# Exponents of the SSD decays as one product, exponentials in PSUM, and two output operations on GpSimd, in a mixer layer on eight cores

## The diff under test

- The exponent of a unit is one product after the mask: its left operand holds the source side of the exponent for a chunk (24 rows: three bf16 parts for each of 4 heads, and ones and marks for the target side), its right operand the target side, 512 columns wide. Both carry the exponent in three bf16 parts instead of two.
- For this, ScalarE's bias is gone. The sums are laid out by VectorE (`ssd_cum`: one memset and four copies more for each direction pair), turned by 4 transposes per 4 chunks ahead of the convolution, copied by ScalarE, and split and masked by VectorE between the convolution's diagonal tiles (`ssd_exponents`, `ssd_targets`, with columns of a small new input, `rows`).
- One ACTIVATE takes the exponentials of a whole bank, from PSUM to the same PSUM bank; VectorE reads them there. A bank of exponents (two of them) is free once VectorE has multiplied it, where before it was free after the exponentials.
- The sum of the two directions and the gating with silu(z) go to GpSimd for all chunks but the last, behind its weighting of x; the weight loads that stand after it in GpSimd's program come later by that. The tile `T_t1` has two buffers.

```diff
--- before.py
+++ after.py
@@ -128,6 +128,18 @@
                            (ident, d1F, triF, d1B, triB, d2F, d2B, ones, tri2, (triF - 1) * 30000.0, (triB - 1) * 30000.0)], axis=1)
 
 
+def host_rows():
+
+
+
+    r = np.arange(128) % 32
+    i, h = (r % 12) // 4, r % 4
+    src, tgt = (r < 12), (r >= 12) & (r < 24)
+    out = [-1.0 * (i >= 1), -1.0 * (i >= 2), src, tgt]
+    out += [tgt & (h == b) for b in range(4)] + [src & (h == b) for b in range(4)]
+    return np.stack([np.asarray(o, np.float32) for o in out], axis=1)
+
+
 def program(table):
     nc = bass.Bass("TRN2", target_bir_lowering=False)
 
...
@@ -172,7 +185,7 @@
             "row": "bcT", "af": "afT", "dtp": "dt_raw", "q": "qT", "k": "kT", "kt": "kit", "vr": "rs",
             "gate": "gate_e", "d1": "Ek", "cF": "cF", "cB": "comb", "kv": "Sg", "po": "og",
             "ot": "oT", "xc": "pad", "cv": "xc", "xt0": "xtok0", "xt1": "xtok1", "bt": "btok", "cum": "cumS", "cb": "CB",
-            "rec": "Srec", "str": "Sst", "bb": "eL", "yin": "yadd", "byf": "t1", "byb": "t2",
+            "rec": "Srec", "str": "Sst", "bb": "scr", "xr": "xr", "yin": "yadd", "byf": "t1", "byb": "t2",
             "bz": "zs", "yta": "yT0", "ytb": "yT1", "yo0": "yst0", "yo1": "yst1"})
 
         A = Room(sb, 0, SB_BYTES)
...
@@ -252,6 +265,8 @@
         dskH = bcT[:, 88:92].bitcast(BF16)
         dskL = bcT[:, 92:100]
         snwT = bcT[:, 100:108]
+        part1, part2, as_src, as_tgt = (bcT[:, 108 + n:109 + n] for n in range(4))
+        tgt_of, src_of = ([bcT[:, o + b:o + b + 1] for b in range(4)] for o in (112, 116))
         REF = 64
         D1b = [cstb[:, 128:256], cstb[:, 384:512]]
         TRIb = [cstb[:, 256:384], cstb[:, 512:640]]
...
@@ -346,11 +360,24 @@
                 assert MA.off <= o_set[1]
                 MA.off = o_front + 8 * 1024
                 self.CB = c3(128, F32)
-                self.T_t1 = MA.take(512, F32)
                 spare = MM if is2d else MA
+                self.T_t1 = [MA.take(512, F32)]
                 self.T_t2 = spare.take(512, F32)
                 self.ssacc = (MA if is2d else MM).take(2 * NCK, F32, 256)
+                self.T_t1.append(MM.take(512, F32) if is2d else self.T_t2)
+                if is2d:
+                    MM.off = MM_ph + 9216
                 self.dskD = spare.take(2 * 4 * 128, BF16).rearrange("p (n j f) -> p n j f", n=2, j=4)
+
+                self.sums = view(sb, MA.base + o_front, NCK * 128, F32).rearrange("p (c q r) -> p c q r", c=NCK, q=4)
+                self.sumsT = view(sb, MM.base + MM_ph + (5120 if is2d else 7168), NCK * 128, F32)
+                self.e_src = self.afT
+                if is2d:
+                    self.e_tgt = [MM.take(512, BF16) for _ in range(3)] + [MA.take(512, BF16) for _ in range(3)]
+                    self.e_tgt += [cst[:, 128 + 256 * n:384 + 256 * n].bitcast(BF16) for n in range(2)]
+                else:
+                    MA.off = o_front + 20480
+                    self.e_tgt = [MA.take(512, BF16) for _ in range(4)]
 
                 MA.off = o_set[1]
                 self.yT = MA.take(8 * NT, BF16).rearrange("p (j t) -> p j t", j=8)
@@ -690,6 +717,13 @@
                 if g > 0:
                     ssd_cum(M, g)
                     ssd_project(M, g, [(j, tl) for j in range(6) for tl in range(NTL)])
+                e.wait_ge(*at("sums", w, g, 1))
+                for c4 in range(NCK // 4):
+                    bk = begin("xr", w, g, c4)
+                    for cc in range(4):
+                        ins = e.transpose(bk[:, cc * 128:(cc + 1) * 128],
+                                          M.sums[:, c4 * 4 + cc].rearrange("p q r -> p (q r)"), identF)
+                    ins.then_inc(*inc("f_xr", w, g, c4))
                 for j in range(6):
                     e.wait_ge(*at("pad", w, g, j, NTL - 1))
                     e.wait_ge(*at("diag", w, g, j))
@@ -729,16 +763,11 @@
 
                 def st_A(u):
                     c, d, half = u
-                    c0 = d * 16 + 8 * g + 4 * half
                     bb = begin("bb", w, g, u, bank=M.units.index(u) % 2)
                     e.matmul(bb.rearrange("p (h t) -> p h t", h=4), identB, negm[d], start=True, stop=False)
-                    for h4 in range(4):
-                        o_ = bb[:, h4 * 128:(h4 + 1) * 128]
-                        e.matmul(o_, M.dtah[:, c, c0 + h4:c0 + h4 + 1].to_broadcast([128, 128]), TRIb[d],
-                                 start=False, stop=False)
-                        ins = e.matmul(o_, M.dtal[:, c, c0 + h4:c0 + h4 + 1].to_broadcast([128, 128]), TRIb[d],
-                                       start=False, stop=(h4 == 3))
-                    ins.then_inc(*inc("f_bb", w, g, u))
+                    q = 2 * d + half
+                    e.matmul(bb, M.e_src[32 * q:32 * q + 24, c * 128:(c + 1) * 128], M.e_tgt[c][32 * q:32 * q + 24, :],
+                             start=False, stop=True).then_inc(*inc("f_bb", w, g, u))
 
                 def from_states(c):
                     gc = slice(c * 128, (c + 1) * 128)
@@ -771,6 +800,7 @@
                                                M.B_tok[:, c, :], start=True, stop=True)
                             ins.then_inc(*inc("f_rec", w, g, si, d, i))
 
+                e.wait_ge(*at("e_tgt", w, g, NCK // 4 - 1))
                 st_A(M.units[0])
                 st_A(M.units[1])
                 for ui, u in enumerate(M.units):
...
@@ -1000,6 +1030,9 @@
                 if g > 0:
                     ssd_cum(M, g)
                     ssd_pad(M, g, [(j, tl) for j in range(6) for tl in range(NTL)])
+                for c4 in range(NCK // 4):
+                    e.wait_ge(*at("f_xr", w, g, c4))
+                    e.copy(M.sumsT[:, c4 * 512:(c4 + 1) * 512], banks.of("xr", w, g, c4)).then_inc(*inc("xr", w, g, c4))
                 for j in range(6):
                     ci = M.conv_channel(g, j)
                     for tl in range(NTL):
@@ -1020,13 +1053,8 @@
                 def exps(ui, u):
                     c, d, half = u
                     e.wait_ge(*at("f_bb", w, g, u))
-                    if ui >= 2:
-                        e.wait_ge(*at("scr", w, g, M.units[ui - 2]))
-                    for h4 in range(4):
-                        hh = half * 4 + h4
-                        ins = e.activation(M.T_eL[ui % 2][:, h4, :], banks.of("bb", w, g, u)[:, h4 * 128:(h4 + 1) * 128],
-                                           AF.Exp, bias=M.SM[:, d, 0, c, hh:hh + 1])
-                    ins.then_inc(*inc("eL", w, g, u))
+                    bb = banks.of("bb", w, g, u)
+                    e.activation(bb, bb, AF.Exp).then_inc(*inc("eL", w, g, u))
 
                 def store_states(i):
                     for si, d, c, on in M.steps(i):
@@ -1034,13 +1062,13 @@
                             e.wait_ge(*at("f_str", w, g, d, c))
                             e.copy(M.Sstore[d][:, c, :], banks.of("str", w, g, d, c)).then_inc(*inc("Sst", w, g, d, c))
 
-                for ui in range(len(M.units) + 4):
+                for ui in range(len(M.units) + 5):
                     if ui < len(M.units):
                         exps(ui, M.units[ui])
                     if ui < M.nstep:
                         store_states(ui)
-                    for c in M.at_slot(ui, 4):
-                        e.wait_ge(*at("yz", w, g, c))
+                    for c in M.at_slot(ui, 5):
+                        e.wait_ge(*at("yz" if c < NCK - 1 else "yzl", w, g, c))
                         if c > 0:
                             e.wait_ge(*at("ssq", w, g, c - 1))
                         o = g * NCK + c
@@ -1314,14 +1342,50 @@
 
             def ssd_cum(M, g):
                 n8 = M.NCK * 8
+                e.memset(M.sums, 0.0).then_inc(*inc("sums", M.w, g, 0))
+                e.wait_ge(*at("sums", M.w, g, 0))
+                e.wait_ge(*at("lndt", M.w))
+                part3 = lambda a: a.unsqueeze(2).to_broadcast([128, M.NCK, 3, 4])
                 for d in range(2):
                     cl = slice(d * 16 + 8 * g, d * 16 + 8 * g + 8)
+                    cum = f8(banks.of("cum", M.w, g, d)[:, 0:n8])
                     e.wait_ge(*at("f_cum", M.w, g, d))
-                    e.wait_ge(*at("lndt", M.w))
-                    e.scalar_tensor_tensor(M.SM[:, d, 0], f8(banks.of("cum", M.w, g, d)[:, 0:n8]), -1.0, M.dta[:, :, cl],
-                                           ALU.mult, ALU.add).then_inc(*inc("ncum", M.w, g, d))
+                    for half in range(2):
+                        e.tensor_copy(M.sums[:, :, 2 * d + half, 12:24].rearrange("p c (i h) -> p c i h", i=3),
+                                      part3(cum[:, :, 4 * half:4 * half + 4]))
+                    e.scalar_tensor_tensor(M.SM[:, d, 0], cum, -1.0, M.dta[:, :, cl], ALU.mult, ALU.add) \
+                        .then_inc(*inc("ncum", M.w, g, d))
+                    e.wait_ge(*at("ncum", M.w, g, d))
+                    for half in range(2):
```

(91 more changed lines are left out.)

## The program it belongs to

```python
def _ssd_scan(x, dt, a, bm, cm, h0):
    # x (b,l,h,p), dt (b,l,h), a (h,), bm/cm (b,l,h,n), chunks of CHUNK tokens
    cum = jnp.cumsum(dt * a, axis=2)
    causal = jnp.tril(jnp.ones((CHUNK, CHUNK), bool))[None, None, :, :, None]
    seg = cum[:, :, :, None, :] - cum[:, :, None, :, :]
    decay_ts = jnp.exp(jnp.where(causal, seg, -jnp.inf))
    scores = jnp.einsum('bcthn,bcshn->bctsh', cm, bm) * decay_ts * dt[:, :, None, :, :]
    y_intra = jnp.einsum('bctsh,bcshp->bcthp', scores, x)
    w_end = jnp.exp(cum[:, :, -1:, :] - cum) * dt
    chunk_state = jnp.einsum('bcsh,bcshn,bcshp->bchpn', w_end, bm, x)
    chunk_decay = jnp.exp(cum[:, :, -1, :])
    ...   # scan: state = state * chunk_decay + chunk_state
    y_inter = jnp.einsum('bcthn,bchpn->bcthp', cm, prev) * jnp.exp(cum)[..., None]
    return (y_intra + y_inter).reshape(b, l, h, p), final

# in the mixer, with both directions:
xbc = jax.nn.silu(_dwconv_grid(xbc, lw['conv_w'], lw['conv_b'], rows))
y = y_f + flip(y_b) + xs.astype(f32) * lw['d_skip'].astype(f32)[:, None]
y = _rmsnorm(y.reshape(b, l, SSD_INNER).astype(h.dtype) * jax.nn.silu(z), lw['ssd_norm_w'])
```

## Where the time went without the edit

| | |
|---|---|
| time, median of 3 runs | 1619.45 us (1614.5 to 1791.91) |
| profiled execution | 1617.26 us |
| its span on the slowest core (core 7) | 1615.7 us |
| the 8 cores | 1605.3 to 1615.7 us, granted clock 0.956 to 0.965 |
| TensorE busy | 1409.0 us (87%) |
| VectorE busy | 661.7 us (41%) |
| ScalarE busy | 647.3 us (40%) |
| GpSimd busy | 205.3 us (13%) |
| chain that ended last | PE 70%, DVE 10%, ACT 7%, issue 7%, DMA 4% |
| unit loops, context | about 583 to 619 and 645 to 682 us of the span |
| unit loops, latents | about 966 to 1041 and 1107 to 1181 us |

### Profiler output for the unedited kernel

One profiled execution on the slowest core, in us unless ns is written; L12 is line 12 of the kernel. 1 busy time (PEld: TensorE's weight loads), 2 busy tenths in 40 slices (PEclk: granted clock), 3 DMA queues, 4 the chain that ended last, 5 costly groups with the idle time before them and its releaser, 6 DMA issues.

```text
span 1615.7 us, 25691 instructions; the slowest of 8 cores (1605.3 to 1615.7 us)
## 1 busy us (share of the span) xinstructions
PE 1409.0 (87%) x8866; PEld 735.8 (46%) x8866; DVE 661.7 (41%) x1311; ACT 647.3 (40%) x1460; POOL 205.3 (13%) x202
## 2 busy tenths in 40 slices
PE   3689999999977888698888997798668999999997
PEld 3344444444434454444444445445443444444444
DVE  2411112111466564756665328715855221221124
ACT  2811111100666465536776146536737111111035
POOL 1110111110112120211111102004000000000000
PEclk9799999999988999899999999999988999999998
DMA  9939766695476861353333512010404333334503
GB/s 227 150 40 126 104 92 91 82 114 54 46 89 84 126 105 27 51 66 47 47 47 53 73 32 41 2 27 1 54 1 53 50 51 49 43 33 49 54 1 157
DMA packets 186706, 106.61 MB, mean 66 GB/s; under 512 B 77629, under 2 KB 183382, under 8 KB 186582
## 3 DMA queue, kind: packets, MB, share of 16 engines
q0 software_dynamic: 172320, 85.24, 42.3%
q1 hardware_dynamic: 14262, 19.73, 3.8%
HBM read 179.70 MB, written 10.49 MB: 118 GB/s over the span
## 4 chain that ended last, share of the span: by engine, by line
PE 70%; DVE 10%; ACT 7%; issue 7%; DMA 4%; SPq 1%; POOL 1%; DVEq 0%; ACTq 0%; POOLq 0%
PE PS L491 64%; DVE SB L1366 2%; DMA SB<-ffn_w_in 2%; ACT SB L1027 2%; DMA SB<-xin 2%; DVE SB L1377 2%; DVE SB L1405 1%; PE PS L507 1%; PE PS L761 1%; DMA y<-SB 1%; DVE SB L1159 1%; DVE SB L1281 1%; SPq L1640 1%; POOL SB L1567 1%; ACT SB L961 1%
## 5 line engine op out<-in xcount | busy, mean ns | idle before, releaser
L491 PE MATMUL PS<-SB 128*128 128x512 bf16 (+4 forms) x6140 | 1161.9, 348 | 60.1 <-DVE SB L1425 14.5
L491 PEld LDWEIGHTS PS<-SB 128*128 128x128 bf16 x6140 | 540.9, 100 | 654.1 <-issue 102.0
L1172 DVE TENSOR_TENSOR SB<-SB,PS 128x512 bf16<-128x512 f32 x132 | 90.5, 687 | 371.8 <-PE PS L491 363.4
L919 ACT ACTIVATE SB<-PS 128x512 f32<-128x512 f32 x132 | 78.5, 597 | 376.6 <-PE PS L491 376.5
L1165 DVE SCALAR_TENSOR_TENSOR SB<-PS,SB 128x512 f32<-128x512 f32 x96 | 71.7, 751 | 212.8 <-PE PS L491 212.8
L1027 ACT ACTIVATE SB<-PS,SB 128x128 f32<-128x128 f32 x384 | 108.4, 374 | 29.3 <-DVE SB L1405 25.5
L893 ACT ACTIVATE SB<-SB 128x512 bf16<-128x512 f32 x96 | 53.3, 618 | 160.9 <-DVE SB L1165 160.9
L1540 POOL DMA_DIRECT2D SB<-ffn_w_in x44 | 38.7, 885 | 466.5 <-PE PS L491 364.2
L1405 DVE TENSOR_TENSOR SB<-SB 128x512 bf16<-128x512 f32 x96 | 66.8, 706 | 20.8 <-ACT SB L1027 20.0
L1159 DVE TENSOR_TENSOR SB<-SB 128x512 f32<-128x512 f32 x96 | 60.8, 687 | 28.0 <-ACT SB L899 27.7
L1540 POOL DMA_DIRECT2D SB<-w_in x52 | 46.2, 898 | 188.2 <-PE PS L491 188.2
(11 more groups left out here) (149 smaller groups left out, 1148.4 us busy)
## 6 DMA issues: line engine op xcount, KB each, us to landing
SB<-ffn_w_in POOLq DMA_DIRECT2D x44, 512.0 KB, 8.2
SB<-w_mod POOLq DMA_DIRECT2D x18, 1024.0 KB, 13.5
SB<-ffn_w_out POOLq DMA_DIRECT2D x16, 704.0 KB, 8.4
SB<-w_in POOLq DMA_DIRECT2D x16, 512.0 KB, 8.0
SB<-w_in POOLq DMA_DIRECT2D x8, 1024.0 KB, 9.6
SB<-w_out POOLq DMA_DIRECT2D x8, 1024.0 KB, 9.7
SB<-xin SPq DMA_DIRECT2D x12, 512.0 KB, 20.2
SB<-w_in POOLq DMA_DIRECT2D x24, 256.0 KB, 6.5
```

The lines of the kernel that those rows point to most:

```text
L491: ins = e.matmul(out, lhsT, rhs, start=(i == 0), stop=(i == last))
L919: e.activation(tmp[n % 3], banks.of("g", i, b, jj, t), AF.Silu).then_inc(*inc("sgt", i, b, jj, t))
L1172: e.tensor_tensor(actT[:, 2 * b + jj, t * 512:(t + 1) * 512], tmp[n % 3], banks.of("u", i, b, jj, t), ALU.mult).then_inc(*inc("actT", i, b ...
```

## Timing with the edit

Run time went up by 3.4%.

The changed kernel takes 1673.26 us (median of 4 runs, 1669.69 to 1705.42) beside 1618.84 us for the kernel before: ratio 1.0338, 95% interval 1.0304 to 1.0372. It is slower by about 54 us. In some executions of every kernel the cores of one die show a lower clock than the other's and the time is longer (1705.42 us here, 1791.91 before); the ratio and the times of the experiments leave these out, and a profile of such an execution is read on the other die. The profiled execution's slowest core is core 5, with a span of 1672.3 us; all eight cores lie between 1658.6 and 1672.3 us and show a granted clock of 0.907 to 0.914, where before it was 0.956 to 0.965.

What follows compares the result with a forecast made beforehand. No engine was taken as full in the unit loops; the gain was capped by the product, exponential and multiply round trip. 28 us saved less 6 and 10 us added left about -12 us: 1606 us, range 1590 to 1619.

Steps and rivals of the forecast that it cites:

- 28 us saved in the unit loops: SSD unit loops: 20 us saved for two latent groups and 8 us for the context groups.
- 16 us added ahead of them: Operand building before the loops: 3 us a latent group, 6 in all; 5 us a context group, 10 in all.
- the held bank: Unit loops: exponents' bank free only after VectorE reads it; each pair of units pays product, exponential, multiply, about 2 us.
- a chunk (5.3 us): Latent unit loops: a chunk of four units takes 5.3 us for 6.89, with two decay products and one addition.
- The context's saving: Context unit loops: three useful chunks a group, 4 us saved each group, 8 in all.
- The context's convolution: Before the context loops: only 0.41 us free behind a tile, so the convolution waits; 5 us a group, 10 in all.
- The split: Between context diagonal tiles: three casts and two corrections of a 128x512 block hold the convolution some 3.5 us.
- the sixteen small operations: Context operand building: after the 3.5 us the convolution waits for most of them, within 5 us a group.
- ScalarE sheds 0.5 us a unit: Unit loops: four 128x128 exponentials, 0.28 us apart, become one ACTIVATE of about 0.60 us.
- The steps of the recurrence: Recurrence: VectorE waits 0.61 us for the state product after 2.16 us of its own; chain untouched.
- GpSimd's two operations: Unit loops: two VectorE operations of 0.69 us a chunk move to GpSimd at some 1.1 us each, fitting free time.
- The second latent group: Before a latent group's loops: operand work nearly fits 2.57 us free behind each diagonal tile; 3 us added a group.

## Afterwards

### Why the prediction was wrong

The forecast was 1606 us, 12 us faster: 28 us saved in the unit loops, 16 us added ahead of them. (A unit is one chunk of 128 tokens in one direction for half of the heads; a chunk has four.) The kernel came out at 1673.26 us for 1618.84, slower by 3.4%.

**The main cause is in the unit loops, and it is the clock together with the held bank.** They were to get 28 us shorter and got 25.6 us longer (215.8 to 241.4 us on one core). While the eight products of 128 rows and 128 columns for each unit's exponents stood in the loop, TensorE's granted clock in it was 0.90 to 0.97; with one product of 24 rows and 512 columns it is 0.61 to 0.69, and in the second half of a latent loop a product of 512 columns takes 0.58 us instead of 0.38, at 1.2 GHz and not 2.4. What that costs shows in the changed kernel with the mask's product issued twice in 128 rows: within one loop, with the same instructions, four units took 8.98 us at 1.2 GHz and 6.34 at 2.4. With the eight products put back and nothing else, the clock was 0.91 to 0.98 and the loops took 216.6 us. With a third bank for the exponents alone they took 223.3 us, with both 201.2 us, 14.6 under the kernel before. So the product of few rows costs 22 to 25 us and the bank that is held until VectorE has read it 15 to 18; without both, the cheaper exponentials and the moved operations do gain, though half of the 28 us that were forecast.

**The step that failed is the one that wasn't taken:** the sum priced a chunk (5.3 us) with TensorE's times at the clock of the kernel before, and said nothing of what the clock would do when eight products of 128 rows a unit become one of 24. At the clock that was granted a latent chunk took 8.3 us. The profile before had a hint in it, but a weak one: each of the four loops had a short stretch at 1.2 GHz, where the dense stretches ahead of them (540 to 575 and 900 to 959 us) had none; their means of 0.90 to 0.97 hardly stand out from the layer's 0.96. How long the engine was busy doesn't explain it (a busy share also grows by itself when the clock falls). Doubling the mask's product in 128 rows brought the clock up to 0.78 to 0.95; doubling it in 24 rows, the same columns, left it at 0.57 to 0.68 with TensorE busy 74.0 of 86.4 us in the last loop. The Trainium skill ("TensorE: Matmul & The Clock Gate", section "What's actually happening") says that a monitor sets this clock by how busy the array has been, in two states of 1.2 and 2.4 GHz. The two levels agree with this trace (granted shares of 0.50 and 1.00, 0.58 and 0.38 us). That an engine can be busy by the profile for 47.5 of 53.8 us, as with the mask's product doubled in 24 rows, and have the low one throughout is not what one reads from that sentence; here the measurement decides.

**The held bank was named and sized too low.** The forecast said that a pair of units now pays product, exponentials and multiply in turn, about 2 us, and made a chunk 5.3 us. With the old products back and two banks a latent chunk took 6.4 to 7.0 us, 6.67 mostly, in place of 6.89 before and 8.3 in the change; with three banks 5.4 to 6.1, 5.73 mostly. What was left out, as the trace reads, is what else stands in TensorE's line behind the wait: the product with x, and in one unit of four the eight products of the skip term. With the old products and two banks VectorE waits 1.22 us for the exponentials there, with three 0.38 us on the skip's products.

**The context's saving rested on the latents' chunk.** The forecast took 4 us a context group, 8 in all, from the latents' 6.89 us. But a context chunk took only 5.80 us before. With the old products back and three banks it took 5.13, and the two context loops together 68.9 us for 68.7; all of the 14.6 us that this kernel gained in the loops are the latents'.

**The context's convolution was sized at little over half.** Forecast: 5 us a group. Measured, from its first product to the first transposes: 15.0 us for 6.5, so 8.5 us in each of two groups. The reason was right and its size wrong. The split held TensorE for 2.89 us; the sixteen small operations on VectorE take 4.18 us together, 0.26 each, and TensorE waits 3.76 us for the diagonal tile behind them. Together the waits grew by 6.4 us. The other 2.1 us were not in the forecast: behind these waits TensorE stood at 1.2 GHz, and the same fourteen products took 5.16 us for 3.19. With this work moved behind the last diagonal tile, for the context alone, the kernel took 1655.45 us, 18 us less.

**Right:** ScalarE sheds 0.5 us a unit (0.58 us for 1.13). The steps of the recurrence kept their 3.37 us (3.36 before), since their chain is untouched. GpSimd's two operations take 1.27 and 1.26 us for the forecast 1.1 and fit its idle time: in the steady part of a latent loop it waits 5.3 to 5.9 us for VectorE before each pair, and it has 0% of the chain. The second latent group loses 2.0 us between the loops, for a forecast of 3.

**The sum, put together,** as the mean of the eight cores, which is 54.3 us longer: 25.9 us in the loops and about 17 in the context's convolutions. Some 12 us are left: 1.7 up to the first loop, 1.1 between the context's loops, 7.2 from there to the latents', 2.0 between those, and half a microsecond less behind them. Of the 7.2, 2.3 go when the eight products are put back, so they hang on the new product too. The longer layout of the sums on VectorE stands in these stretches, but it wasn't tested by itself; this part stays open.

### What to carry to other kernels

When work is taken off TensorE in a loop that isn't dense, look at the granted clock of that loop before and after, and at the rows of what replaces it, not at the columns alone: replacing eight full-height products by one of 24 rows saved 512 columns a unit and cost 22 to 25 us, since everything else of TensorE there went from 2.4 to 1.2 GHz for much of the loop. Work put "between" the tiles of another chain must fit the free time of the shortest case: this work cost a latent group 2 us between nine-tap tiles, and a context group, which has half of it, 8.5 us between three-tap ones. And when a result is read where it lies in PSUM, the bank is held for one engine more: count its banks again (a third one gave back 15 to 18 us).

### What the runs showed of the hardware

- With the same columns, the rows of a product went with a different clock: 512 columns more per unit in 128 rows raised the granted clock in the loops from 0.61 to 0.69 up to 0.78 to 0.95; the same columns in 24 rows left it at 0.57 to 0.68, though TensorE was busy for 82 to 86% of those loops.
- An exponents' product of half the columns, but of 24 rows, took nearly as long even at the full clock: from the start of the mask's product to the start of the products with x, with the operands of both ready, the changed kernel took 0.63 us with one product of 24 rows and 512 columns (1020.90 to 1021.53), the kernel before 0.66 us with eight of 128 rows and 128 columns (1016.85 to 1017.51, core 7). At the low clock the former took 1.05 us (1066.19 to 1067.24).
- The same instructions of one loop took 8.98 us at a granted clock of 0.50 and 6.34 at 1.00 (four units, mask's product twice in 128 rows).
- One ACTIVATE of 128x512 from PSUM to the same PSUM bank takes 584 ns, about as long as another one from PSUM to SBUF (597 ns), and VectorE's multiply takes the same 684 ns whether it reads the exponentials in PSUM or, in the kernel before, in SBUF (685 ns, median).
